# High parts of the split weights as steps of their own one tile ahead, in two places, with a fourteenth place in the slab ring, and SiLU ahead of the evacuation

## The diff under test

High parts become steps of their own, `("hi", kind, s)`: one stands ahead of each A step and makes the high part of the next tile. Two are made in the norm step. The ring of high parts has two places instead of three, and the 4 KB of the third become a fourteenth place of the slab ring; after the last f tile the places together are as many as before. The SiLU of tile s - 1 is done ahead of the evacuation of tile s instead of behind it and behind the high parts.

```diff
-    ("A", "S", 0), ("A", "S", 1), ("dt",), ("dtT",), ("A", "S", 2), ("dtg",), ("B", "C", 1), ("dtd",),
-    ("A", "S", 3), ("T", "C", 0), ("B", "z", 0), ("dtc",), ("segin",), ("cconv",), ("A", "S", 4), ("dtL",), ("cact",), ("B", "z", 1),
...
+    ("A", "S", 0), ("hi", "S", 2), ("A", "S", 1), ("dt",), ("dtT",), ("hi", "S", 3), ("A", "S", 2), ("dtg",), ("B", "C", 1), ("dtd",),
...
+    ("hi", "S", 4), ("A", "S", 3), ("T", "C", 0), ("B", "z", 0), ("dtc",), ("segin",), ("cconv",), ("hi", "S", 5), ("A", "S", 4), ("dtL",), ("cact",), ("B", "z", 1),
...
+    ("hi", "S", 11), ("A", "S", 10), ("sT", 2), ("qkT", 1), ("B", "wk", 2),
...
+    ("hi", "f", 1), ("A", "f", 0), ("sT", 7), ("B", "q", 0), ("hi", "f", 2),
+    ("A", "f", 1), ("sY", 7), ("hgA", 0), ("hgL", 0), ("B", "q", 1), ("hi", "f", 3), ("hgB", 0), ("xhi", 0), ("qsilu",), ("hgE", 0), ("own", 0), ("hgC", 0),
+    ("A", "f", 2), ("T", "q", 0), ("ownload",), ("own2", 0), ("B", "gate", 0), ("hi", "f", 4), ("ssmq", 1),
+    ("A", "f", 3), ("hgA", 1), ("hgL", 1), ("hi", "f", 5), ("ssmn", 1), ("hgB", 1), ("hgE", 1), ("own", 1), ("hgC", 1), ("hgS", 0), ("B", "gate", 1), ("xhi", 1),
+    ("A", "f", 4), ("T", "ssm", 1), ("own2", 1), ("B", "og", 0), ("hi", "f", 6),
+    ("A", "f", 5), ("hi", "f", 7), ("hgA", 2), ("hgL", 2), ("hgB", 2), ("hgE", 2), ("own", 2), ("hgC", 2), ("hgS", 1), ("B", "brssm", 2), ("merge", "brssm", 2), ("xhi", 2), ("xhi", 3),
...
-HI_RING, RAW_RING = 3, 13
-AHEAD = 6
+HI_RING, RAW_RING = 2, 14
...
-         (LAST_F, None, tuple(("ACTS", a) for a in (0, 4, 8, 20, 24, 28)) + tuple(("HI", a) for a in (0, 4, 8))),
+         (LAST_F, None, tuple(("ACTS", a) for a in (0, 4, 8, 20, 24, 28)) + tuple(("HI", a) for a in (0, 4))),
@@ -899,19 +898,14 @@
         def _(act):
             f = nc.scalar.activation
             ch = Chain(act, "act_chain")
-            made = [0]
-
-            def hi_parts(upto, after):
-
-                while made[0] < min(upto + 1, NSLABS) and HI_BEFORE.get(made[0], -1) <= after:
-                    n = made[0]
-                    made[0] += 1
-                    if DIRECT[n]:
-                        continue
-                    act.wait_ge(sem(f"raw_in{SLOT[n]}"), 16 * (SLOT_USE[n] + 1))
-                    if n in HI_BEFORE:
-                        act.wait_ge(sem("slab_used"), HI_BEFORE[n] + 1)
-                    f(w_hi[ORDER[n] % HI_RING][:], raw[SLOT[n]][:], ACT.Copy).then_inc(sem("hi_ready"), 1)
+
+            def high_weights(kind, c):
+
+                n = FIRST_SLAB[kind, c]
+                act.wait_ge(sem(f"raw_in{SLOT[n]}"), 16 * (SLOT_USE[n] + 1))
+                if n in HI_BEFORE:
+                    act.wait_ge(sem("slab_used"), HI_BEFORE[n] + 1)
+                f(w_hi[ORDER[n] % HI_RING][:], raw[SLOT[n]][:], ACT.Copy).then_inc(sem("hi_ready"), 1)
 
             tables = [None]
 
@@ -934,7 +928,8 @@
 
             def all_tokens(kind, s):
                 n, use = FIRST_SLAB[kind, s], A_USE[kind, s]
-                hi_parts(n + 1, n - 1)
+                if kind == "S" and s and ("csilu", s - 1) not in STEPS:
+                    conv_silu(s - 1)
                 b = bank[use % 2]
                 act.wait_ge(sem("slab_used"), n + 1)
                 if kind == "f":
@@ -945,9 +940,6 @@
                     wait(act, "conv", s - 1)
                     ins = f(xpad[s % 2][:, 0:T], b[:], ACT.Copy)
                 ins.then_inc(sem("a_evac"), 1)
-                hi_parts(n + AHEAD, n)
-                if kind == "S" and s and ("csilu", s - 1) not in STEPS:
-                    conv_silu(s - 1)
 
             def conv_silu(j):
                 act.wait_ge(sem("conv"), j + 1)
@@ -983,13 +975,11 @@
 
             def own_tokens(kind, c):
                 n = LAST_SLAB[kind, c]
-                hi_parts(n + 1, FIRST_SLAB[kind, c] - 1)
                 if kind == "C":
                     u = UNIT["C", c]
                     wait(act, "b_evac", u - 1)
                     act.wait_ge(sem("slab_used"), n + 1)
                     f(c_tok[:, 512 * c:512 * c + 512], bank[2 + u % 2][0:OWH, :], ACT.Copy).then_inc(sem("b_tmp"), 1)
-                    hi_parts(n + AHEAD, n)
                     return
                 if kind == "down":
                     if c in DOWN_ENDS:
@@ -1034,9 +1023,9 @@
                     rstd(x_rs[:, t:t + 1], x_ss[:, t:t + 1], D).then_inc(sem("x_rs"), 1)
                     if t:
                         high_part(t - 1)
-                hi_parts(FIRST_SLAB["S", 0], -1)
+                high_weights("S", 0)
                 high_part(TT - 1)
-                hi_parts(FIRST_SLAB["S", 0] + 2, -1)
+                high_weights("S", 1)
 
             def high_part(t):
                 act.wait_ge(sem("x_T"), t + 1)
@@ -1257,7 +1246,7 @@
                 down_squares(2)
                 row_rstd(2)
 
-            do = {"uxe": up_residual,
+            do = {"hi": high_weights, "uxe": up_residual,
                   "A": all_tokens, "B": own_tokens, "T": token_to_channel, "norm": norm, "lb": lower_bound, "dtg": dt_log,
                   "ogsilu": og_silu, "hgL": hg_log, "hgE": hg_exp, "dt": dt_softplus, "dtc": dt_decays,
                   "dtL": own_decays, "own": own_exps, "hgS": hg_scores, "xhi": token_scale, "xload": token_load, "memTload": memory_load, "X": scores_by_tokens,
```

More of the change, by code:

```diff
@@ L71 @@
 STEPS = [("norm",), ("B", "C", 0), ("lb",), ("memTload",),
[13 rows of a table removed]
-    ("A", "S", 16), ("sT", 4), ("gsig", 4), ("gsig", 5), ("gsig", 2), ("pnorm",),
[5 rows of a table removed]
[L91 to L96, removed]
[19 rows of a table added]
+    ("hi", "S", 23), ("A", "S", 22), ("xload", 2), ("xload", 3), ("sY", 6), ("merge", "brxa", 0), ("B", "brxa", 1), ("merge", "brxa", 1), ("B", "brssm", 0), ("merge", "brssm", 0),
+    ("hi", "f", 0), ("A", "S", 23), ("csilu", 23), ("B", "brssm", 1), ("merge", "brssm", 1),
+    ("hi", "f", 1), ("A", "f", 0), ("sT", 7), ("B", "q", 0), ("hi", "f", 2),
+    ("A", "f", 1), ("sY", 7), ("hgA", 0), ("hgL", 0), ("B", "q", 1), ("hi", "f", 3), ("hgB", 0), ("xhi", 0), ("qsilu",), ("hgE", 0), ("own", 0), ("hgC", 0),
+    ("A", "f", 2), ("T", "q", 0), ("ownload",), ("own2", 0), ("B", "gate", 0), ("hi", "f", 4), ("ssmq", 1),
+    ("A", "f", 3), ("hgA", 1), ("hgL", 1), ("hi", "f", 5), ("ssmn", 1), ("hgB", 1), ("hgE", 1), ("own", 1), ("hgC", 1), ("hgS", 0), ("B", "gate", 1), ("xhi", 1),
     ("gsig", 0), ("gsig", 1),
-    ("A", "f", 4), ("T", "ssm", 1), ("own2", 1), ("B", "og", 0),
-    ("A", "f", 5), ("hgA", 2), ("hgL", 2), ("hgB", 2), ("hgE", 2), ("own", 2), ("hgC", 2), ("hgS", 1), ("B", "brssm", 2), ("merge", "brssm", 2), ("xhi", 2), ("xhi", 3),
+    ("A", "f", 4), ("T", "ssm", 1), ("own2", 1), ("B", "og", 0), ("hi", "f", 6),
+    ("A", "f", 5), ("hi", "f", 7), ("hgA", 2), ("hgL", 2), ("hgB", 2), ("hgE", 2), ("own", 2), ("hgC", 2), ("hgS", 1), ("B", "brssm", 2), ("merge", "brssm", 2), ("xhi", 2), ("xhi", 3),
     ("A", "f", 6), ("own2", 2),
```

## The program it belongs to

```python
h = rmsnorm(x, norm_mix_pre)
proj = h @ w_in            # HGRN2 q|f|i|gate, Mamba z|xBC|dt, memory q, 3 branch gates
y_hg  = hgrn2_mixer(hq, hf, hi, hog, lb, hg_norm_w)       # gated recurrence, chunks of 32
xbc   = silu(causal_conv4(sxbc) + conv_b)                 # inside the Mamba-2 mixer
y_ssm = mamba2_mixer(...)                                 # 8 groups, state 128, chunks of 64
y_xa  = memory_cross_attention(xq, rmsnorm(mem), w_mem_kv)
merged = g0 * (y_hg @ w_br_hg) + g1 * (y_ssm @ w_br_ssm) + g2 * (y_xa @ w_br_xa)
x = x + rmsnorm(merged @ w_out)
g, u = split(rmsnorm(x) @ w_ffn_up)
return x + rmsnorm((silu(g) * u) @ w_ffn_down)
# SEQ 512, D_MODEL 1024, FFN 2816, all float32
```

## Where the time went without the edit

| | |
|---|---|
| median of 3 runs | 510.34 us |
| time of the profiled execution | 508.06 us |
| span of its slowest core | 506.0 us (cores 503.4 to 506.0) |
| TensorE matmul busy | 485.0 us (96%) |
| VectorE busy | 275.4 us (54%) |
| ScalarE busy | 217.2 us (43%) |
| GpSimd busy | 79.4 us (16%) |
| granted TensorE clock, mean of the core | 0.996 |
| TensorE matmul busy from 120 to 150 us | 29.29 us of 30 |
| TensorE matmul busy from 490 to 495 us | 3.89 us of 5 |
| DMA share from 430 to 440 us | 1.00 (331 GB/s) |
| DMA moved | 130.78 MB, 258 GB/s on average |
| high parts (`w_hi`, ScalarE, line 914) | 32, 1053 ns each |
| low parts (`w_lo`, GpSimd, line 584) | 31, 2469 ns each |
| evacuation of an S tile (ScalarE, line 946) | 24, 597 ns each |

### Its profile

The page is one execution under the profiler, slowest core; times in us unless marked ns, Lnnn a source line. Parts: engine busy times, 40 slices in busy tenths (PEclk is TensorE's granted clock), DMA queues, the critical chain, the costliest instruction groups (busy, mean ns, idle before and its releaser), DMA issues.

```text
span 506.0 us, 6999 instructions; the slowest of 8 cores (503.4 to 506.0 us)
## 1 busy us (share of the span) xinstructions
PE 485.0 (96%) x2560; PEld 304.5 (60%) x2560; DVE 275.4 (54%) x500; ACT 217.2 (43%) x374; POOL 79.4 (16%) x53
## 2 busy tenths in 40 slices
PE   6999999999999999999999999999999999999993
PEld 3585556666766576587764665656868863333341
DVE  2775587458864552985447737585650125633311
ACT  3643465225223723773223235965744432442311
POOL 2041112213211130320301322113000000000000
PEclk9999999999999999999999999999999999999998
DMA  7999678775558665354769995999699979999993
GB/s 185 343 337 294 209 244 244 256 237 170 184 198 281 214 206 194 96 169 126 251 228 287 330 337 165 275 359 335 262 301 344 352 243 304 327 345 338 312 339 120
DMA packets 39730, 130.78 MB, mean 258 GB/s; under 512 B 4305, under 2 KB 8657, under 8 KB 39442
## 3 DMA queue, kind: packets, MB, share of 16 engines
q1 hardware_dynamic: 35008, 125.36, 75.6%
q10 hardware_dynamic: 4690, 4.99, 3.3%
HBM read 130.07 MB, written 0.26 MB: 258 GB/s over the span
## 4 chain that ended last, share of the span: by engine, by line
PE 84%; DMA 7%; DVE 3%; ACT 3%; issue 1%; SPq 1%; DVEq 0%; ACTq 0%
PE bank L616 34%; PE bank L705 33%; DMA raw<-in_stream 7%; PE bank L629 4%; PE bank L713 2%; PE bank L818 2%; PE bank L839 2%; PE bank L873 1%; PE bank L856 1%; PE bank L829 1%; PE bank L832 1%; PE bank L841 1%; PE bank L779 1%; DVE cv L1305 1%; PE bank L683 1%
## 5 line engine op out<-in xcount | busy, mean ns | idle before, releaser
L584 POOL TENSOR_TENSOR w_lo<-raw,w_hi 128x1024 fp32r<-128x1024 f32 x31 | 76.5, 2469 | 270.1 <-ACT w_hi L914 270.1
L616 PE MATMUL bank<-h_hi,w_hi 128*128 128x512 f32 (+1 forms) x264 | 105.3, 399 | 1.4 <-issue 1.4
L616 PE MATMUL bank<-h_lo,w_hi 128*128 128x512 f32 (+1 forms) x264 | 101.5, 384 | 0.0
L616 PE MATMUL bank<-h_hi,w_lo 128*128 128x512 f32 (+1 forms) x264 | 101.5, 384 | 0.0
L982 ACT ACTIVATE btmp<-bank 64x512 f32<-64x512 f32 (+1 forms) x52 | 29.9, 583 | 116.0 <-PE bank L705 115.4
L705 PE MATMUL bank<-raw,own_st 128*64 128x512 f32 (+1 forms) x288 | 73.0, 598 | 1.0 <-DMA raw<-in_stream 1.0
L1305 DVE SCALAR_TENSOR_TENSOR cv<-xpad,cols,cv 128x512 f32<-128x512 f32 x72 | 68.2, 947 | 2.5
L616 PEld LDWEIGHTS bank<-h_hi,w_hi 128*128 128x128 f32 x264 | 49.6, 188 | 27.9 <-issue 17.8
L616 PEld LDWEIGHTS bank<-h_hi,w_lo 128*128 128x128 f32 x264 | 49.6, 188 | 10.1
L616 PEld LDWEIGHTS bank<-h_lo,w_hi 128*128 128x128 f32 x264 | 49.7, 188 | 9.3 <-issue 0.5
L1303 DVE TENSOR_SCALAR cv<-xpad,cols 128x512 f32<-128x512 f32 x24 | 15.3, 638 | 65.2 <-ACT xpad L946 59.9
(11 more groups left out here) (268 smaller groups left out, 564.2 us busy)
## 6 DMA issues: line engine op xcount, KB each, us to landing
raw<-in_stream SPq DMA_DIRECT2D x234, 512.0 KB, 9.8
h_tok<-in_x SPq DMA_DIRECT2D x4, 512.0 KB, 9.6
xt<-in_x ACTq DMA_DIRECT2D x4, 512.0 KB, 8.9
memT<-in_memT ACTq DMA_DIRECT2D x1, 1024.0 KB, 9.7
mem<-in_mem ACTq DMA_DIRECT2D x1, 1024.0 KB, 8.4
q_tok<-in_x_own ACTq DMA_DIRECT2D x1, 256.0 KB, 8.8
zg<-in_post ACTq DMA_DIRECT2D x1, 256.0 KB, 10.4
zg<-in_fpost ACTq DMA_DIRECT2D x1, 256.0 KB, 8.7
```

Source lines behind the costliest of these rows:

```text
L584: g.tensor_tensor(w_lo[SLOT[n]][:], raw[SLOT[n]][:], w_hi[ORDER[n] % HI_RING][:].bitcast(F32), ALU.subtract).then_inc(sem("lo_pool"), 1)
L616: last = mm(bank[use % 2][:, c], l[:, w], rr[:, k, c], start=k == 0 and j == 0, stop=k == KT - 1 and j == 2)
```

## A guess before measuring

TensorE was taken to bound the kernel up to about 360 us, with transfers still following it at 400 us. Terms of 0.7 + 0.2 + 0.3 = 1.2 us gave a forecast of 509.2 us, range 507.6 to 511.2.

## On the chip

The edit saved 0.78% of the run time.

The changed kernel takes 506.5 us (median of 4 runs, 505.54 to 506.81), the kernel before 510.34 us (median of three runs, 509.74 to 510.84). The ratio is 0.9922, with a 95% interval of 0.9901 to 0.9943: 2.9 to 5.1 us less.

The account below looks back on a forecast made before the run.

Parts of the forecast that it names:

- the sum: Gain from three TensorE waits, for the CBT copy, the decays and a high part: 0.7 + 0.2 + 0.3 = 1.2 us.
- What bounds the kernel: Up to about 360 us TensorE; at 400 us transfers still follow it, so time saved before then moves the end forward.
- 0.7 us at 133 us: At 131.75 us a high-part copy and a SiLU precede the CBT copy; TensorE's 0.71 us wait for it goes.
- 0.2 us for the decays at 68 us: At 63.05 us a copy stands ahead of the decay exponentials; the 0.2 us wait for the decays shrinks.
- 0.3 us of a weight load that waited for a high part: Of a 0.8 us weight load that waited for a high part, perhaps 0.3 us comes back.
- Two places and one tile ahead suffice: A copy (1.05 us) and a subtraction (2.47) fit into one 5.71 us tile, so one tile ahead and two places suffice.
- The opposite outcome: ScalarE stalls in order; five or six tiles start 0.5 us late: 3 us less 0.7, about 512.6 us; slower chance 0.18.
- The fourteenth place gives little: The extra slab place gives little: of 2.9 us waited for slabs, most is after 490 us, where places are unchanged.
- The range: Predicted time of the changed kernel: 507.6 to 511.2 us around 509.2 us.

## Looking back

### Why the prediction missed: four waits were left out of the sum

**The main cause.** The kernel is faster because the high parts of the weights became steps of their own. That alone, with SiLU behind the evacuation and with the old rings, put TensorE 3.16 us ahead of the kernel before by 478 us; the whole change puts it 3.07 us ahead, inside the measured 2.9 to 5.1 us. (The medians differ by 3.84 us; the 0.8 us above the lead are not accounted for.) The median span of cores at full clock fell by 3.25 us with it alone (507.9 to 504.65 us). The moved SiLU alone gave 0.94 us, and put back in the changed kernel it made no difference (3.03 against 3.07 us). Of the gain of the steps for the high parts half is high parts that are no longer late (0.94 us at 277 us, 0.6 us at 341 us), 1.17 us is VectorE no longer held up by GpSimd's subtraction before 208 us, and 0.5 us are two short waits at 68 and 133 us.

**What bounds the kernel: right.** TensorE was said to bound it up to about 400 us, with the transfers following it, so that time saved there moves the end. The lead of 3 us is still there at 478 us, the stream of slabs ends earlier (DMA share 0.35 instead of 1.00 from 490 to 495 us), and the spans are about 2 to 3.6 us shorter.

**The sum: the step that failed.** The gain was added up as 0.7 + 0.2 + 0.3 = 1.2 us, for a wait of TensorE for the copy of CBT, a wait for the decays and a weight load that waited for a high part. The sum counted the 0.71 us of idle TensorE between 120 and 150 us but not the 1.08, 0.77, 0.87 and 0.55 us in the windows from 180, 240, 270 and 330 us, so these four waits stood at nothing. Term by term:

- 0.7 us at 133 us, the whole wait for the copy of CBT: 0.24 us came. In the changed kernel the copy starts as soon as its own matmuls are done, at 131.7 us, but TensorE waits for the 0.39 us that it takes, and 0.5 us of the wait are left. The term was mis-sized.
- 0.2 us for the decays at 68 us: 0.26 us. Right.
- 0.3 us of a weight load that waited for a high part: nothing; no step of the lead is there. The weight load at 125.44 us had 0.81 us of idle time before it, put down to the high part, while the matmuls ran on. The same load of the changed kernel, at 124.17 us, has the same 0.81 us, put down to "issue".
- Left out: 0.94 us at 277 us and 0.6 us at 341 us (0.44 in the changed kernel). TensorE waited for low parts whose high part was made too late: the loop stopped six slabs ahead, though ScalarE was idle. With the limit at ten and nothing else changed both came back on three of four cores. The profile names both waits "issue" (0.87 and 0.55 us), which hides what they wait for.
- Left out: 0.84 us at 256 us, where TensorE waited for a SiLU that stood behind an evacuation. SiLU first, alone, gives it (0.27 to 1.10 us).
- Left out: 1.17 us at 208 us. GpSimd's subtraction ran beside a convolution of VectorE, and its three taps took 4.35 us; in the changed kernel no subtraction is there and they take 2.33 us. The kernel before, VectorE and GpSimd:

```profile
201.55 4.35 DVE L1305 SCALAR_TENSOR_TENSOR cv<-xpad,cols,cv 128x512 f32<-128x512 f32 x3
...
201.95 2.61 POOL L584 TENSOR_TENSOR w_lo<-raw,w_hi 128x1024 fp32r<-128x1024 f32 x1 [13.61 <-ACT w_hi L914]
```

A GpSimd subtraction of this size, added beside that convolution to the changed kernel with thirteen places, held VectorE for 2.16 us, moved one of its later instructions beside the next subtraction (0.7 us more) and cost TensorE 2.2 us there, so the overlap itself is the cost, not the order of work on ScalarE. In the changed kernel, with SiLU first, 0.7 us are given back at 210 us, where the softmax falls beside a subtraction. Nothing in the change aims at where the subtractions fall, so this 1.17 us is luck of placement: with high parts up to ten slabs ahead in the kernel before, the subtractions fell beside 13 of 24 convolutions instead of seven, and TensorE lost 1.6 us or more at one of them.

**Two places and one tile ahead suffice: right.** Before the first products of a tile TensorE sat idle for 0.0 us in all, after 1.4 us in the kernel before. The copy and the subtraction do fit into a tile. The opposite outcome, five or six tiles late by 0.5 us each and 512.6 us, did not come: ScalarE was idle for 0.2 us in all before its high-part copies.

**The fourteenth place gives little: right.** With thirteen places and all else as changed the lead is 3.35 us, against 3.07 us with fourteen. The median span at full clock is 502.8 us; on the same chip fourteen places with SiLU put back had 502.65 us. Why the lead is 0.3 us larger with thirteen stays open.

**The range** (507.6 to 511.2 us) ended 1.1 us above the measured 506.5 us; the four uncounted windows hold 3.27 us.

On the shared ports the Trainium skill (SBUF — State Buffer, "SBUF: two separate sides") says that a pair of ports shared by VectorE and GpSimd is an exclusive lock, "not a bandwidth split", held for a whole instruction. The traces agree: the convolution's operations are longer by 2.0 to 2.2 us, most of the 2.4 to 2.6 us of GpSimd's instruction. The same page limits this to VectorE operations with two SBUF inputs, against a GpSimd operation that reads SBUF, or in a two-port mode; here two products of VectorE that read a bank of PSUM kept their 1.27 us beside a subtraction. The TENSOR_SCALAR that grew from 0.55 to 2.71 us reads one SBUF tile and a column of scalars, and no run here shows which of the two cases it is.

### What to carry to other kernels

Where the bounding engine is 96% busy, list every window in which it is idle and find for each the instruction that ended just before it resumed, "issue" included; here 3 us lay in six steps up, none over 1.3 us, and one of 0.7 us down. A helper that works "as far ahead as it may" runs in its engine's order at the places where it is called: give it a step of its own, placed by when its result is needed. Look at what its new place falls beside: here the same kind of move gained 1.17 us in one kernel and lost 1.6 us or more in another. Place GpSimd's two-operand work where VectorE is idle or reads PSUM, above all when TensorE waits next for VectorE.

### What the runs showed of the hardware that was not expected

- A GpSimd subtraction of 128 x 1024 numbers, 2.4 us, lengthened whatever VectorE operation on SBUF operands it met: a 0.55 us TENSOR_SCALAR to 2.71 us, three taps from 2.33 to 4.35 us, two softmax operations from 0.88 to 2.66 us, a 0.21 us product to 0.92 us. In the records of core 4 of the kernel before one held up the taps of seven of 24 convolutions and the first operation of two more; in those of core 0 of the changed kernel, the taps of one and the first operation of two. The time held is recorded as busy time of the VectorE instruction, not as a wait.
- With high parts up to ten slabs ahead a wait of TensorE of 1.62 us at 248 us was followed on core 0 by a granted clock of 0.54 over 3.7 us, most of it at 1.2 GHz, and then 0.99 again at 2.4 GHz; on cores 1 and 4 the same wait was followed by no fall (1.00). With the added GpSimd subtraction a wait of 2.1 us at 206 us was followed by 0.72 over the 6 us from 208 us on core 0, and by no fall on core 7 (1.00). The wait of 1.08 us at 208 us in the kernel before was followed by none. So a wait can cost as much again in clock: the first cost 3.2 us where the clock fell and 1.6 us where it did not.
